# Two pairs of unread identity products on TensorE, placed in two waits of layer 2's mixer

### What is the reference?

```python
def conv_mixer(h, dw_w, dw_b, ln_g, ln_b):
    a, gate = jnp.split(h, 2, axis=-1)
    u = a * jax.nn.sigmoid(gate)
    y = lax.conv_general_dilated(u, dw_w[:, None, :], ..., feature_group_count=B_WIDTH) + dw_b   # 31 taps
    mu = jnp.mean(yf, axis=-1, keepdims=True)
    var = jnp.mean(jnp.square(yf - mu), axis=-1, keepdims=True)
    yn = (yf - mu) * lax.rsqrt(var + EPS) * ln_g + ln_b
    return jax.nn.silu(yn)

def reference(...):
    for layer in range(2):
        hn = rmsnorm(x, norm_mix_g[layer])
        proj = hn @ w_in + b_in
        m_out = mixer(proj[..., :-X_WIDTH])          # layer 1: HGRN2, layer 2: conv_mixer
        xq = proj[..., -X_WIDTH:]
        kv = mem_n @ xattn_w_kv[layer]
        x_out = cross_attn(xq, kv[..., :X_WIDTH], kv[..., X_WIDTH:])
        x = x + jnp.concatenate([m_out, x_out], axis=-1) @ w_out[layer]
        hn = rmsnorm(x, norm_ffn_g[layer])
        gu = hn @ ffn_w_gu[layer]
        x = x + (jax.nn.silu(gu[..., :FFN_HIDDEN]) * gu[..., FFN_HIDDEN:]) @ ffn_w_down[layer]
    return rmsnorm(x, final_norm_g)
```

### What does the change do?

After the first step of the channel mean, ahead of the wait for the probabilities, and again ahead of the wait for the last step of the mean, TensorE does two products of the identity with the first 512 columns of `x` (128 x 128 by 128 x 512, f32) into PSUM bank 1. Nobody reads them.

```diff
@@ -101,6 +101,7 @@
 AHEAD = 3
+KEEP_UP = 2
@@ -1701,10 +1702,18 @@
             pe.wait_ge(c_ub, 4)
             own_turn(1)
+            def keep_up():
+
+                for j in range(KEEP_UP):
+                    mm(ps[:, 1, :], ident[:, :], x[:, 0:BLK], start=True, stop=True)
+
             for i, (first, last) in enumerate(MEAN_STEPS):
+                if i == 2:
+                    keep_up()
                 pe.wait_ge(c_done, i + 1)
                 ins = channel_mean(4, y, first, last)
                 if i == 0:
+                    keep_up()
                     pe.wait_ge(s_norm, 2)
                     for t in range(MT):
                         for h in range(XH):
```

### Where does the old version spend its time?

One profiled execution on the slowest core, in us unless ns is written; L12 is line 12 of the kernel. 1 busy time (PEld: TensorE's weight loads), 2 busy tenths in 40 slices (PEclk: granted clock), 3 DMA queues, 4 the chain that ended last, 5 costly groups with the idle time before them and its releaser, 6 DMA issues.

```text
span 489.0 us, 6693 instructions; the slowest of 8 cores (487.9 to 489.0 us)
## 1 busy us (share of the span) xinstructions
PE 460.5 (94%) x2218; PEld 363.8 (74%) x2218; DVE 366.9 (75%) x368; ACT 305.9 (63%) x379; POOL 18.2 (4%) x35
## 2 busy tenths in 40 slices
PE   1799999999999999999999999999996999999994
PEld 1588888888899899897788888854456566877772
DVE  2879665755487677967999988515987767999993
ACT  3654368533433546829977776427837586999962
POOL 0007100000000000000000000000210000000001
PEclk9999999999999999999999999999997799999998
DMA  8999079420099644599999999999999999999901
GB/s 231 329 335 322 3 218 320 151 87 0 9 306 334 233 153 170 184 300 342 348 342 347 344 345 308 338 347 340 294 312 314 316 319 338 338 287 352 332 9 21
DMA packets 17953, 126.18 MB, mean 258 GB/s; under 512 B 1984, under 2 KB 2112, under 8 KB 3072
## 3 DMA queue, kind: packets, MB, share of 16 engines
q1 hardware_dynamic: 17920, 125.76, 77.9%
HBM read 125.49 MB, written 0.26 MB: 257 GB/s over the span
## 4 chain that ended last, share of the span: by engine, by line
PE 72%; issue 11%; DVE 7%; ACT 6%; DMA 3%; SPq 0%; DVEq 0%; ACTq 0%
PE ps L1300 17%; PE ps L1302 16%; PE ps L1301 16%; PE ps L1614 4%; ACT wH L523 4%; DMA raw<-weights 3%; PE ps L1453 2%; PE ps L1306 2%; PE ps L1307 2%; PE ps L1699 2%; PE ps L1409 1%; PE ps L1320 1%; DVE lo_more L864 1%; DVE rows_dve L1148 1%; DVE wL L864 1%
## 5 line engine op out<-in xcount | busy, mean ns | idle before, releaser
L864 DVE TENSOR_TENSOR wL<-raw,wH 128x2048 fp32r<-128x2048 f32 x68 | 154.6, 2288 | 15.4 <-ACT wH L523 10.5
L523 ACT ACTIVATE wH<-raw 128x2048 fp32r<-128x2048 f32 x68 | 129.8, 1916 | 27.2 <-PE ps L1302 14.8
L864 DVE TENSOR_TENSOR lo_more<-raw_more,wH 128x2048 fp32r<-128x2048 f32 x32 | 73.0, 2285 | 6.9 <-ACT wH L523 6.9
L523 ACT ACTIVATE wH<-raw_more 128x2048 fp32r<-128x2048 f32 x32 | 61.1, 1914 | 2.4 <-PE ps L1302 2.4
L1300 PE MATMUL ps<-wH,hnH 128*128 128x512 f32 x96 | 38.3, 399 | 0.1
L1301 PE MATMUL ps<-wH,hnL 128*128 128x512 f32 x96 | 37.4, 390 | 0.0
L1300 PE MATMUL ps<-wH,hfH 128*128 128x512 f32 x88 | 35.4, 402 | 0.4 <-DVE lo_more L864 0.3
L1306 PE MATMUL ps<-wH,hf 128*128 128x512 f32 x84 | 34.4, 410 | 0.8 <-DVE hf L896 0.2
L1301 PE MATMUL ps<-wH,hfL 128*128 128x512 f32 x88 | 34.4, 391 | 0.0
L1614 PE MATMUL ps<-raw,hn 128*128 128x512 f32 x72 | 32.0, 594 | 0.0
L1302 PE MATMUL ps<-wL,hnH 128*128 128x512 f32 x80 | 31.2, 390 | 0.0
(11 more groups left out here) (288 smaller groups left out, 970.6 us busy)
## 6 DMA issues: line engine op xcount, KB each, us to landing
raw<-weights SPq DMA_DIRECT2D x79, 1024.0 KB, 13.2
raw_more<-weights SPq DMA_DIRECT2D x35, 1024.0 KB, 11.7
bias_rows<-rows SPq DMA_DIRECT2D x2, 1024.0 KB, 14.4
xrow<-xw SPq DMA_DIRECT2D x3, 512.0 KB, 13.6
mrow<-mem SPq DMA_DIRECT2D x1, 1024.0 KB, 21.7
x<-xw SPq DMA_DIRECT2D x1, 512.0 KB, 3.4
fin_row<-rows SPq DMA_DIRECT2D x1, 512.0 KB, 13.5
out<-res SPq DMA_DIRECT2D x1, 256.0 KB, 2.9
```

Of the source, the lines that this page charges most:

```text
L523: A(wH[:, i % HI, :], raw_slots[SLOT[n]], ACT.Copy).then_inc(hi_ready, 1)
L864: V.tensor_tensor(lo_slots[SLOT[n]], raw_slots[SLOT[n]], wH[:, i % HI, :].bitcast(F32), ALU.subtract).then_inc(lo_ready, 1)
```

### What were the times without the change?

| | |
|---|---|
| time, median of 3 runs | 491.36 us |
| the profiled execution: its time | 490.51 us |
| its span on the slowest core (core 6) | 489.0 us |
| spans of the 8 cores | 487.9 to 489.0 us |
| mean granted TensorE clock of the 8 cores | 0.982 to 0.987 |
| busy: TensorE / VectorE / ScalarE | 94% / 75% / 63% |

### What was predicted before the run?

The prediction took TensorE's own order of work, partly at half clock, as the bound. Of up to 5.5 us at stake it counted 4.4 us as kept, from 491.36 us to 487.0 us, range 485.0 to 491.2.

### Faster or slower?

Faster: a run takes 0.63% less time than it did.

The kernel with the added products takes 0.9937 of the time before, 95% interval 0.9917 to 0.9956: about 3.1 us less (2.2 to 4.1) of 491 us. The three that count took 487.81, 487.86 and 488.06 us, and the four of before 490.82 to 491.36 us, with a median of 490.95 us (the 491.36 us given for the time before is the median of three executions of which one is left out here).

The account below looks back on a forecast made before the run.

Parts of the forecast that it names:

- The clock stays up: Around the mean's waits: clock stays at 2.4 GHz, as small products and waits between dense ones are under 4 us long.
- The pairs fit into the waits: First pair ends inside the 2.10 us wait; second fills the 1.80 us wait, may overrun by 0.1 to 0.2 us.
- Up to 5.5 us of TensorE work at stake, 4.4 us kept: From 374.56 us, about 11 us at half clock would take 5.5; waiting for VectorE afterwards leaves 4.4 us saved.
- It survives to the end, as the stream isn't the limit: At the kernel's end: the saving should last, since TensorE works on for 15 us after the weight stream has ended.
- The rival: Clock falls at 372 us anyway, second pair takes about 3.6 us, mean 1.7 us late, about 493 us; no chance given.

### Why was the prediction right in direction and too large in size?

The forecast was 487.0 us, which is 4.4 us off 491.36. The kernel with both pairs of products took 487.81 to 488.06 us, 3.1 us (2.2 to 4.1) less than before. The forecast range of 485.0 to 491.2 us also held the 490.95 us of before, so lying in it says little; what counts is the mechanism.

**What sets the outcome.** The gain is TensorE's granted clock. Before the change it was 1.2 GHz for 10.2 us (two cores) or 13.7 us (six) of layer 2's mixer, and the time from the mean to the fold after the output projection was 29.2 to 30.5 us; with both pairs it is 2.4 GHz throughout and that time is 26.1 us on all eight. That the clock does it, and not the presence of the products, shows in one execution of a variant with eight small products (64 columns) in each wait: seven cores kept the clock and had spans of 483.8 to 485.0 us, one lost it and took 488.4 us with the same instructions. The Trainium skill, TensorE: Matmul & The Clock Gate, Part 1, tells of two states, 1.2 and 2.4 GHz, with the lower as the default that activity lifts; the windows of this case agree, at 0.50 and 1.00 with values between only where a window holds a change.

**"The clock stays up" held, but the reason given is not borne out.** The prediction argued from the length of the sparse pieces between dense products, under 4 us. The longest that was left was 4.2 us (375.1 to 379.4 us on core 6), and the length doesn't order the variants. With one dense product in each wait it was 5.1 us (on a core that kept the clock), and 32 of 72 cores kept the clock; with eight small products in each wait there was no dense product for 11.5 us (367.1 to 378.6 us on core 3), and 56 of 72 kept it. What the rows support is narrower: with either wait left empty the clock fell on all eight cores profiled, with both filled by two dense products it fell on none of 24 (three executions), and with less in each it fell on some.

**"The pairs fit into the waits" held.** Each took 1.94 us. The first ended 0.3 us before the probabilities came. The second was forecast to overrun its wait of 1.80 us by up to 0.2 us and didn't: the last step of the mean started 0.14 us after its data, as before. At 2.4 GHz the products ahead of that wait end earlier; on cores 5 and 7 of the kernel before, where the clock fell only at 373.1 to 373.2 us, the wait was 2.05 us.

**"Up to 5.5 us of TensorE work at stake, 4.4 us kept" was right for one core, and there partly by luck.** Core 6, on which the sum was made, saved 4.40 us between the mean and the fold. But the prediction put the loss of 1.1 us behind the variance and the attended products, where the normalised rows and the low halves of the weights wait for VectorE, and that piece lost only 0.22 us (8.92 us from the first mixed product to the fold, for 8.70). Nearly all of the loss lay ahead of it: the small products from the last step of the mean to the attended ones took 3.96 us, where half of the 6.00 us of before would be 3.00, in part since TensorE, now faster, met `ypart` and `xo` before VectorE and ScalarE had them ready. The attended products came down from 9.66 to 7.10 us. And the moments at which the clock falls and returns differ by core, so the eight saved 3.1 to 4.4 us, 3.7 us in the mean.

**"It survives to the end, as the stream isn't the limit" held for the gain, but not on every core of the profiled execution.** Six cores took 82.0 us from the fold to their last fold product, before and after. Cores 4 and 6 took 82.5 and 82.8 us: ScalarE, which had waited for no weight transfer there before, waited 4.7 and 4.3 us for them, and TensorE waited for the split weights that came late for that reason. The weights were late themselves: from 465 to 470 us the DMA engines still had a busy share of up to 0.36, on the eight cores of before at most 0.04. With eight small products in each wait, seven cores took the same 26.1 us from the mean to the fold, had a share of at most 0.02 there, and lost nothing behind it. So the reserve that the prediction read, TensorE's 15 us of work behind the end of the stream, was enough for a stream on time. On core 6 some 2 us more of transfers were left at 460 us (share 1.00 to 465 and 0.36 to 470 us, for 0.87 and 0.03), and there it was not enough.

**The mis-sized term** is thus the gain kept at the end, 4.4 us forecast and 3.1 us measured. Two causes show in the profiled execution: the sum was made on the core that had most to gain (4.4 us, 3.7 in the mean of eight), and weights and TensorE were late. TensorE reached the products of the mean 0.6 us later in the mean of the cores (core 6 by 0.86; a weight transfer was 1.0 us late there already at 67 us), and it lost another 0.2 us behind the fold (core 6 0.82). The lateness isn't only of that one execution: the spans of the 24 cores in the three that count have a mean of 485.3 us, those of the 56 cores that kept the clock with eight small products 484.7 us, for the same stretch of 26.1 us where both were profiled. The variants were timed on another occasion, so whether the kernel with both pairs or the occasion makes this 0.6 us stays open.

**The rival** of the prediction was a clock that falls at 372 us all the same, with the second pair overrunning and 493 us. It didn't come about: the clock fell on no core. With the second pair alone this fall and the overrun of 1.9 us (on core 1) both did, yet the kernel took 0.997 of the time before, since the clock was back at 374.7 to 378.2 us in place of 383 to 386 us. That rival had the cost and missed what pays for it.

### What carries over to other kernels?

Where a profile shows TensorE's granted clock at 0.50 in a stretch that is on the chain, filling its short waits with products that nobody reads can pay. Best they end before what is waited for, though here a pair that overran by 1.9 us still gained. Read the saving from a neighbour or an execution that kept the clock, not as half of the time at the lower clock (10.2 us at 1.2 GHz cost 3.8 us, not 5.1). With several cores the time is that of the worst one: a filler that kept the clock on five to seven of the eight cores gained 0.6 us, one that kept it on all gained 3.1 us, so count the cores that keep the clock and don't go by their mean. Try both waits together: the first pair alone gained nothing measurable and the second about half.

### What did the runs show of the hardware that was not expected?

- The same program loses the clock on some cores and keeps it on others in one execution: with one dense product in each wait 32 of 72 cores kept it, with eight small ones 56 of 72, with two dense ones 24 of 24. The moment of the fall before the change lies between about 370 and 373 us on the eight cores, without a difference in what TensorE did. The Trainium skill, TensorE: Matmul & The Clock Gate, Part 1, tells of such a spread for the start of a kernel (6, 11 or 14 slow products in runs of the same kernel); here it shows in the middle of one.
- No long idle time stood ahead of the fall: before the change the clock of core 0 fell at about 370.1 us, 0.9 us into the first wait and behind 2.3 us of small products, and that of core 5 at about 373.2 us.
- With eight products of 64 columns in each wait, reached at 2.4 GHz, the clock stayed up on most cores; yet before the change TensorE worked on such products without a break from 375.0 to 380.5 us at 0.50, and the clock came back only 5.2 us (core 6) into the dense products that followed.
- From the fold after the output projection to the last fold product the time is 81.98 to 82.01 us on 46 of the 48 cores profiled: a microsecond saved or lost in the stretch arrives whole at the end, unless the weights are late, as on the other two.
